# Two routings with the mask ahead of the weights, identity products in TensorE's waits, and halved first weight requests

### What is the reference?

```python
qkv = h @ w_in                                        # first block: 1024 x 3072
q, k, v = jnp.split(qkv, 3, axis=-1)
...
def hier_moe(h, w_rg, b_rg, w_re, b_re, w_gate, w_up, w_down):
    g_logits = (t @ w_rg) + b_rg
    g_prob = jax.nn.softmax(g_logits, axis=-1)
    g_idx = jnp.argmax(g_logits, axis=-1)
    g_w = jnp.take_along_axis(g_prob, g_idx[:, None], axis=-1)
    e_logits = jnp.einsum('td,dge->tge', t, w_re) + b_re
    e_sel = jnp.take_along_axis(e_logits, g_idx[:, None, None], axis=1)[:, 0]
    top_v, top_i = lax.top_k(e_sel, EXPERT_TOP_K)
    top_w = jax.nn.softmax(top_v, axis=-1)
    ...                                               # gates = one-hot of the group x (g_w x weights of the two)
    hid = jax.nn.silu(jnp.einsum('td,edf->tef', t, w_gate)) * jnp.einsum('td,edf->tef', t, w_up)
    y = jnp.einsum('tef,efd->td', hid * gates[:, :, None], w_down)
```

### Which lines change?

The router's logits of both token tiles go to one PSUM bank, and one addition of the bias takes both. In both routings VectorE computes the mask as soon as the two experts are known, then the shifts for the exponentials; the places are taken up with 4096 added where the mask is zero, so that the slot comparison needs no product with the mask, and one comparison over all experts and tiles (`slots_equal`) gives the first one-hot. The weights, the gate table, the other rounds' tables and the gated one-hot come behind it. In the loops over experts the plain one-hot is one comparison too. `keep_busy` issues products of the identity matrix into PSUM that nothing reads, at six places. Of the first attention weights, cells 0, 2 and 4 are requested in halves of 256 columns: the first halves, then the rows of small vectors, then the second halves.

```diff
+        def keep_busy(pe, bank, count):
+            for _ in range(count):
+                pe.matmul(bank[:, P:2 * P], ident[:, :], ident[:, :], start=True, stop=True)
...
+        def slots_equal(v, out_, pos, col, n, slots):
+            ids = slot_ids[:, 0:slots].unsqueeze(1).unsqueeze(1).broadcast_to((P, NT, n, slots))
+            return v.tensor_tensor(out_.rearrange("p t (e s) -> p t e s", e=n), ids, slot_table(pos, col, n, slots), ALU.is_equal)
...
-                last = pe.matmul(ps[t][:, 0:4 + ne], part_logits[:, t * P:(t + 1) * P], unused[:, 0:4 + ne], start=True, stop=True)
+                last = pe.matmul(logits_of(ps[0], 4 + ne)[:, t, :], part_logits[:, t * P:(t + 1) * P], unused[:, 0:4 + ne], start=True, stop=True)
...
+        def load_attn_half(sp, i, half):
+            o = half * 256
+            sp.dma_start(cell(i)[:, :, o:o + 256], w_cols(inp["attn_w_in"][0], i * 512 + o, i * 512 + o + 256)).then_inc(
+                sem(f"m1_loaded{i}" if half == 0 else f"m1_late{i}"), 16)
...
-            load_attn(sp, (0, 2))
+            for i in (0, 2, 4):
+                load_attn_half(sp, i, 0)
...
-            load_attn(sp, (4,))
+            for i in (0, 2, 4):
+                load_attn_half(sp, i, 1)
...
+                        if h == 2:
+                            pe.wait_ge(sem(f"m1_late{2 * w}"), 16)
...
+            keep_busy(pe, ps[4], 17)
             hT_tensor(pe, 1, 1)
...
                 def route_tensor(pe):
+                    keep_busy(pe, ps[4], 9 if k == 0 else 12)
                     pe.wait_ge(sem("masked"), k + 1)
...
                     first_max(e2, EP, v2, m2, oh2)
+                    v_step(v.tensor_tensor(em_, oh1, oh2, ALU.add))
+                    spread(mask, em_).then_inc(sem("masked"), 1)
+                    v.tensor_tensor(gs, G, per(gm, NG), ALU.subtract).then_inc(sem("g_shifted"), 1)
                     v.tensor_tensor(d12, v2, v1, ALU.subtract).then_inc(sem("d12"), 1)
+                    v.wait_ge(sem("masked"), k + 1)
+                    v_step(v.tensor_scalar(left_out, mask[:, :, 0:ne], -FAR, FAR, ALU.mult, ALU.add))
+                    v.wait_ge(sem("places"), k + 1)
+                    v_step(v.tensor_tensor(pos[:, :, 0:ne], ps[1][:, 0:NT * ne].rearrange("p (t n) -> p t n", t=NT), left_out, ALU.add))
+                    slots_equal(v, first_oh, pos, 0, 2, SLOTS).then_inc(sem("oh_first0"), 1)
                     v.wait_ge(sem("g_exp"), k + 1)
...
-                    v_step(v.tensor_tensor(em_, oh1, oh2, ALU.add))
...
-                    pair_slots(v, tmp[:, 1024:1280], pos, mask).then_inc(sem(f"oh_first{k}"), 1)
...
-                    pair_slots(v, tmp[:, 1280:1536], pos, gate).then_inc(sem(f"oh_done{k}"), 1)
...
-                    quad_slots(v, oh, mask, 4 * it + 4)
+                    slots_equal(v, oh, pos, 4 * it + 4, 4, QSLOTS)
...
+                keep_busy(pe, out_ps[0], 7)
...
                 hT_tensor(pe, 2, 0)
+                keep_busy(pe, ps[7], 2)
                 hT_tensor(pe, 2, 1)
+                keep_busy(pe, ps[0], 2)
                 hT_wait(pe, 2)
```

More of the change, by code:

```diff
@@ L68, in build @@
             rows_0 qk_psum colsB_psum qk_out att_a att_aT_psum v_out att_aT colsB_done att_av att_o att_biased o_normed
-            oT_psum oT_done_v oT_done_a y1_x sig_c lam_sums lam_exp att_max att_exp o_ms o_root ada_chain g_psum g_out""".split()
+            oT_psum oT_done_v oT_done_a y1_x sig_c lam_sums lam_exp att_max att_exp o_ms o_root ada_chain g_psum g_out m1_late0 m1_late2 m1_late4""".split()
         STAGE = """
@@ L80, in build @@
             i_inner_out i_across i_across_out i_solved i_solved_out i_turned i_map_m i_exp_g i_turned_out i_mdone i_end
-            state_zero state_psum state gated sa_psum y_out modc2_psum modc2_out y_var y_root""".split()
+            state_zero state_psum state gated sa_psum y_out modc2_psum modc2_out y_var y_root y_sq y_centred y_normed""".split()
         LAST = """
@@ L448, in router_pick, with logits_of, slot_table, slots_times @@
             ins.then_inc(sem("router_pick"), 1)
+        FAR = 4096.0
+        def logits_of(bank, n):
+            return bank[:, 0:P].rearrange("p (t n) -> p t n", t=NT)[:, :, 0:n]
+        def slot_table(tab, col, n, slots):
+            cols = tab[:, :, col:col + n] if isinstance(col, int) else tab[:, :, bass.ds(col, n)]
+            return cols.unsqueeze(3).broadcast_to((P, NT, n, slots))
+        def slots_equal(v, out_, pos, col, n, slots):
+            ids = slot_ids[:, 0:slots].unsqueeze(1).unsqueeze(1).broadcast_to((P, NT, n, slots))
+            return v.tensor_tensor(out_.rearrange("p t (e s) -> p t e s", e=n), ids, slot_table(pos, col, n, slots), ALU.is_equal)
+        def slots_times(v, out_, oh, gate, col, n, slots):
+            return v.tensor_tensor(out_.rearrange("p t (e s) -> p t e s", e=n), oh.rearrange("p t (e s) -> p t e s", e=n),
+                                   slot_table(gate, col, n, slots), ALU.mult)
         def router_tensor(pe, k, ne):
@@ L687, in project_v @@
                             pe.wait_ge(sem(f"m1_loaded{4 + h // 4}"), 16)
+                        if h == 2:
+                            pe.wait_ge(sem("m1_late4"), 16)
                         if h:
@@ L915, in clear_router @@
         def clear_router(pool, k, ne):
-            pool.memset(router_w(ne), 0.0).then_inc(sem("router_clear"), 1)
+            pool.memset(tmp[:, 2048:2560 + NG], 0.0).then_inc(sem("router_clear"), 1)
         def load_router(sp, k, wg, we, bg, be):
@@ L1104, in build @@
         quad_oh = tmp[:, 1024:1280].rearrange("p (t n) -> p t n", t=NT)
[L1106 to L1113, removed]
         def route(k, ne, has_bg):
@@ L1140, in route @@
             esel, e2, oh1, oh2, ew, em_ = [t2(NT, EP) for _ in range(6)]
-            cnt, thr, rf = t2(ne), t2(4), t2(4)
+            cnt, thr, rf, left_out = t2(ne), t2(4), t2(4), t2(NT, ne)
+            first_oh = tmp[:, 1024:1280].rearrange("p (t n) -> p t n", t=NT)
+            first_ohw = tmp[:, 1280:1536].rearrange("p (t n) -> p t n", t=NT)
             def per(a, n):
@@ L1168, in route_vector @@
                 def route_vector(v):
-                    v_step(v.memset(pos, 0.0))
-                    v_step(v.memset(mask, 0.0))
+                    v_step(v.memset(pos, FAR))
                     v_step(v.memset(gate, 0.0))
@@ L1173, in route_vector @@
                     v.wait_ge(sem("logits"), k + 1)
[L1174 to L1179, removed]
+                    v_step(v.tensor_tensor(L, logits_of(ps[0], NR), bias.unsqueeze(1).broadcast_to((P, NT, NR)), ALU.add))
                     G = L[:, :, 0:NG]
@@ L1189, in first_max, with spread @@
                         v_step(v.tensor_tensor(oh, oh, per(best, n), ALU.is_equal))
+                    def spread(dst, src):
+                        return v.tensor_tensor(dst[:, :, 0:ne].rearrange("p t (g e) -> p t g e", g=NG),
+                                               ohg.unsqueeze(3).broadcast_to((P, NT, NG, EP)),
+                                               src.unsqueeze(2).broadcast_to((P, NT, NG, EP)), ALU.mult)
                     first_max(G, NG, gm, em, ohg)
-                    v.tensor_tensor(gs, G, per(gm, NG), ALU.subtract).then_inc(sem("g_shifted"), 1)
                     v_step(v.tensor_tensor(prod, E4, ohg.unsqueeze(3).broadcast_to((P, NT, NG, EP)), ALU.mult))
@@ L1209, in route_vector @@
                     v_step(v.tensor_tensor(ew, oh1, oh2, ALU.add))
[L1210 to L1218, removed]
+                    v_step(spread(gate, ew))
+                    v.wait_ge(sem("oh_first0"), 1)
+                    slots_times(v, first_ohw, first_oh, gate, 0, 2, SLOTS).then_inc(sem("oh_done0"), 1)
                     for q in range(1, ROUNDS):
-                        v.tensor_copy(mask[:, :, q * ne:(q + 1) * ne], mask[:, :, 0:ne])
                         v.tensor_copy(gate[:, :, q * ne:(q + 1) * ne], gate[:, :, 0:ne])
[L1222 to L1228, removed]
+                        v.tensor_scalar(pos[:, :, q * ne:(q + 1) * ne], pos[:, :, 0:ne], -float(q * SLOTS), None, ALU.add)
+                    gate_add(v, 1, 2)
                     v_step(v.tensor_reduce(cnt[:, 0:1], ps[1][:, 2 * ne:3 * ne], X, ALU.max))
-                    pair_slots(v, tmp[:, 1024:1280], pos, mask).then_inc(sem(f"oh_first{k}"), 1)
                     for q in range(1, ROUNDS):
@@ L1492, in route_quads @@
             esel, e2, oh1, oh2, ew, em_ = [t2(NT, EP) for _ in range(6)]
-            cnt, thr, rf, first_slot = t2(1), t2(QROUNDS), t2(1), t2(QROUNDS)
+            cnt, thr, rf, first_slot, left_out = t2(1), t2(QROUNDS), t2(1), t2(QROUNDS), t2(NT, ne)
+            table_slot = mask[:, 0, ne:ne + QROUNDS]
             def per(a, n):
@@ L1505, in route_pool @@
                     pool.wait_ge(sem("branch_out"), 8)
-                    pool.memset(pos, 0.0).then_inc(sem("prio"), 1)
-                    pool.memset(mask, 0.0).then_inc(sem("prio"), 1)
```

(44 more changed lines are left out.)

### What did one profiled run look like?

How to read it: one execution, slowest core, us unless ns; L and a number is a source line. 1 busy time by engine, 2 the same in 40 slices (tenths; PEclk the granted TensorE clock), 3 DMA queues, 4 the chain that set the end, 5 groups by cost and what they waited for, 6 DMA issues and landing times.

```text
span 1273.5 us, 15357 instructions
## 1 busy us (share of the span) xinstructions
PE 1030.2 (81%) x6055; PEld 597.4 (47%) x6055; DVE 464.8 (36%) x1147; ACT 234.7 (18%) x576; POOL 41.7 (3%) x93
## 2 busy tenths in 40 slices
PE   4899996999999989988999999695464747474647
PEld 1788844444344437766788685541221213131213
DVE  1469836232221256975953462521010101010211
ACT  2233302111111131324511100220101011010101
POOL 0000000000000010100101400000000000000000
PEclk9999897999999989989999999797877868786878
DMA  9785956999999999313213236879999999999997
GB/s 370 257 338 199 378 193 258 372 430 427 427 428 428 428 354 400 122 67 108 92 38 141 101 104 266 350 297 426 425 422 425 420 428 419 431 421 428 420 427 294
DMA packets 76926, 406.12 MB, mean 319 GB/s; under 512 B 18665, under 2 KB 20006, under 8 KB 54216
## 3 DMA queue, kind: packets, MB, share of 16 engines
q1 hardware_dynamic: 76872, 405.38, 78.8%
HBM read 403.14 MB, written 2.23 MB: 318 GB/s over the span
## 4 chain that ended last, share of the span: by engine, by line
PE 56%; DMA 30%; DVE 8%; SPq 3%; issue 2%; ACT 1%; POOL 0%; DVEq 0%
DMA ring<-in_expert_w_gate 8%; PE ps L1714 7%; DMA side<-in_expert_w_up 6%; DMA ring<-in_expert_w_up 6%; PE ps L1306 5%; DMA side<-in_expert_w_down 5%; PE ps L678 4%; PE ps L2770 3%; PE ps L1722 3%; PE ps L1991 3%; DMA side<-in_expert_w_gate 2%; PE ps L691 2%; DMA ring<-in_expert_w_down 2%; PE ps L3251 2%; PE ps L988 2%; PE ps L1360 2%
## 5 line engine op out<-in xcount | busy, mean ns | idle before, releaser
L1306 PE MATMUL ps<-ring,hT_sb 128*32 128x512 f32 x672 | 127.7, 737 | 161.6 <-DMA ring<-in_expert_w_gate 53.6
L1306 PEld LDWEIGHTS ps<-ring,hT_sb 128*32 128x32 f32 x672 | 32.8, 132 | 251.0 <-issue 251.0
L1714 PE MATMUL ps<-ring,hT_sb 128*64 128x512 f32 x448 | 114.6, 602 | 2.8 <-DMA ring<-in_expert_w_gate 2.7
L1447 DVE TENSOR_TENSOR tmp<-ps,tmp 128x512 f32<-128x512 f32 x8 | 5.5, 692 | 189.6 <-ACT tmp L1435 189.6
L678 PE MATMUL ps<-hT_sb,ring 128*128 128x256 f32 x256 | 62.2, 394 | 2.7 <-DVE hT_sb L414 2.7
L1306 PE MATMUL ps<-side,hT_sb 128*32 128x512 f32 x224 | 63.0, 726 | 0.0
L1714 PEld LDWEIGHTS ps<-ring,hT_sb 128*64 128x64 f32 x448 | 35.6, 139 | 55.5 <-issue 55.4
L1426 ACT ACTIVATE hT_sb<-ps,modc 128x128 f32<-128x128 f32 x72 | 27.1, 456 | 184.9 <-PE ps L1287 184.9
L1991 PE MATMUL ps<-hT_sb,ring 128*128 128x256 f32 (+1 forms) x240 | 59.4, 403 | 0.0
L1722 PE MATMUL ps<-ring,tmp 128*64 128x512 f32 x256 | 56.7, 595 | 0.0
L678 PEld LDWEIGHTS ps<-hT_sb,ring 128*128 128x128 f32 x256 | 48.1, 195 | 13.8 <-issue 4.6
(11 more groups left out here) (535 smaller groups left out, 1620.2 us busy)
## 6 DMA issues: line engine op xcount, KB each, us to landing
ring<-in_expert_w_gate SPq DMA_DIRECT2D x12, 4096.0 KB, 20.6
ring<-in_expert_w_up SPq DMA_DIRECT2D x12, 4096.0 KB, 31.6
ring<-in_expert_w_down SPq DMA_DIRECT2D x22, 2048.0 KB, 18.0
ring<-in_expert_w_up SPq DMA_DIRECT2D x16, 2048.0 KB, 16.7
ring<-in_expert_w_down SPq DMA_DIRECT2D x7, 4096.0 KB, 20.1
ring<-in_expert_w_gate SPq DMA_DIRECT2D x12, 2048.0 KB, 18.3
side<-in_ada_w SPq DMA_DIRECT2D x20, 1024.0 KB, 6.3
ring<-in_w_in SPq DMA_DIRECT2D x9, 2048.0 KB, 11.2
```

Source lines behind the costliest of these rows:

```text
L1306: last = pe.matmul(bank[es, :], xg[:, c, es], w[e][:, c, :], start=(c == 0), stop=(c == KC - 1))
L1714: last = pe.matmul(bank[e * SLOTS:(e + 1) * SLOTS, :], xg[:, c, e * SLOTS:(e + 1) * SLOTS], dst(e, j, par)[:, c, :], start=(c == 0), stop= ...
```

### How long did it take before?

| what | value |
|---|---|
| median of 3 runs | 1276.04 us (1274.27 to 1285.02) |
| the profiled execution's own time | 1275.19 us |
| its span | 1273.5 us |
| TensorE matmul busy | 1030.2 us (81%) |
| VectorE busy | 464.8 us (36%) |
| ScalarE busy | 234.7 us (18%) |
| moved by DMA | 406.12 MB, mean 319 GB/s |
| chain that ended last | PE 56%, DMA 30%, DVE 8%, SyncE's queue 3% |

### What was predicted before the run?

Three stretches were taken to bound the kernel where changed: TensorE's front wait for value weights and the two routings. With products ahead of the second block's projections, 3 + 6 + 5 + 1 = 15 us, so 1261 us, range 1253 to 1270.

### What happened to the run time?

The edit saved 1.5% of the run time.

The changed kernel takes 1260.84 us (median of 4 runs, 1259.97 to 1261.15) where the kernel before took 1276.86 us in the same set of runs; the ratio is 0.985, with a 95% interval of 0.9812 to 0.9887 (the two medians alone give 0.987). The kernel before scatters: of its 33 runs in this study 13 lie between 1281.9 and 1285.1 us and 20 between 1274.3 and 1278.3 us (where the clock is listed, its mean is 0.897 in the former and 0.903 in the latter), while the 23 runs of kernels with the new order of the routings show no such upper group.

What follows compares the result with a forecast made beforehand.

Steps and rivals of the forecast that it cites:

- Front: TensorE's 3.10 us wait for the value weights after its first projection goes through half requests; 3 us taken off.
- First routing: Shorter VectorE chain, gather and count products in the first block's routing: 6 us less, some 7 at best.
- the terms named (2.1, 0.3, 1, 2.6 and 1.5 us): First routing: weights' arithmetic and mask 2.1, merged additions 0.3, positions and comparison 1, gather 2.6, count products about 1.5 us.
- if the identity products hold it high, 2.6 us go: First gather: 6.22 us against 3.57 later, blamed on TensorE's low clock after its wait; holding the clock saves 2.6 us.
- the 6 us are passed on whole: First block's expert stage: bound by expert weights, yet transfers also wait for TensorE (share 0.17 in 216 to 223 us).
- Second routing: Could free 8 us; transfers bound the stage behind, only their gap closes, 4.5 us plus about 1 around; 5 us taken.
- The products ahead of the second block's projections: A few identity products ahead of the second block's projections, put at 1 us gained.
- The feared overrun of the identity products at the low clock: Identity products at low clock outlast TensorE's waits; with slower half requests, 1284 us; slower by over 1% given 0.05.
- The halved rows: Front: half requests' rows, half as long, move slower and delay conditioning weights some 12 us; with the overrun, 1284 us.

### Why was the prediction right?

The forecast was 1261 us, and 1260.84 us were measured. The main cause is the new order of the two routings with the one comparison: with it alone, without identity products and half requests, the kernel took 1268.68 us, 8.2 us less than the 1276.86 us before, and its trace has the two routings 8.8 us shorter, of 11.8 us for the whole change. The identity products on top of it brought 5.9 us more (1262.77 us), the half requests on top of both the last 1.9 us. In another sequence the parts weigh differently: without the identity products the changed kernel took 1264.74 us, so that they were worth 3.9 us there; added alone to the kernel before they gave 3.9 us, half requests alone 2.8 us. The mechanism was right, but that the sum came out to 0.2 us is luck: several terms were off and the errors cancelled.

- Front: the prediction took off the whole 3.10 us for which TensorE waited for the value weights. The wait is gone, and 2.65 us were found up to the first normalisation; the projection ahead took 0.6 us longer in this trace (9.59 for 8.96 us, granted clock 0.50 in 34 to 38 us where it had been 0.62). A bound not foreseen lies just behind: four small vectors stand behind the second halves in the queue, and VectorE's first softmax needs them. The changed kernel did not wait for it, but with the half requests alone TensorE waited 1.9 us there, and without the identity products 2.9 us.
- First routing, 6 us forecast, though the terms named (2.1, 0.3, 1, 2.6 and 1.5 us) add up to 7.5 us; 5.43 us were won up to the end of the gate projection. The mask came 2.16 us earlier after the logits (2.4 forecast), the count products fell from 2.37 to 1.34 us (a gain of 1.03, 1.5 forecast), places to one-hot won 0.86 us (1 forecast), and the transposes and the router won 0.54 us, of which nothing had been said. The step that failed is "if the identity products hold it high, 2.6 us go": the gather went only from 6.22 to 5.38 us. The count products still ran at the full clock; it fell in the wait of 0.82 us behind them, and the gather began at 0.50 and had a mean of 0.70. Identity products where the change puts them do not settle this: with none at all the gather took 5.27 us, and with the same products, the same routing and whole requests at the front it took 3.84 us, at the full clock throughout. What decides between these stays open. With four identity products put between counts and gather, both gathers ran at the full clock (3.66 and 3.71 us), and the kernel took 1256.93 us.
- The prediction held that the 6 us are passed on whole, since the transfers wait for TensorE too. That held in part: the rest of the first block's experts took 1.57 us longer than in the trace before. Over the eight traces (before, changed and six variants) that stretch took 231.3 to 233.7 us and did not follow the lead with which it began: 231.29 us in the kernel before, 231.25 us in the one with four more products ahead of each gather, which had the greatest lead. What moves it stays open.
- Second routing: the prediction had 8 us freed, held that only a gap of 4.5 and about 1 us in the transfers behind it can be closed, and took 5 us. 6.34 us were freed and 6.07 kept. Fewer were freed, as this gather too only went from 6.66 to 5.47 us, and the gap had been read too small. Against the 424 GB/s that the stage moves behind it, the kernel before moved 362, 95, 315 and 375 GB/s in the 6.65, 7.01, 3.85 and 19.14 us from the gather on. That is room for 9.6 us, by (424 - rate) x length / 424 summed; the idle share of the transfer engines gives 7.3 us for the same four stretches. The changed kernel leaves 3.3 us of it by the same sum. With four more products ahead of the gather 1.55 us more were won up to its end and still came through: from there that stage took 435.8 to 436.2 us in all eight traces.
- The products ahead of the second block's projections, 1 us forecast; the stretch is 2.02 us shorter. The projections took 13.97 us in all four traces with products, and 15.56, 16.18 and 16.05 us in three without; but a fourth without products also had 13.97. So this part is not the products' alone in every execution. Another 0.64 us, of which nothing had been said, lie between the projections and the second routing.
- The feared overrun of the identity products at the low clock did not happen: they ran at the full clock (1.00 in 186.6 to 191.1 us), the seventeen ended 0.70 us before the tile that they wait for, the twelve 0.24 us before the mask. The halved rows did move more slowly, 350 GB/s in 26 to 30 us where whole rows moved 388, but TensorE's waits for the conditioning weights did not grow (11.1 us up to 190 us before, 9.8 us in the changed kernel).

The Trainium skill, "TensorE: Matmul & The Clock Gate", section "What's actually happening", says that "the default state is throttled, and activity releases the throttle", and that where a change of clock falls differs from run to run. The traces agree as far as they go: one and the same projection code took 13.97 us in one kernel without identity products and 16.05 us in another. The Trainium skill, "VectorE: DVE Perf Modes", section "The TRN2 errata — SBUF-src ops pay a fixed extra latency per instruction", says that many small tiles pay a cost that a large one pays once. The trace agrees: in the second routing eight comparisons of 32 columns, which also multiplied by the mask, took 1.75 us, one of 256 columns without that 0.44 us.

### What carries over to other kernels?

In a chain of short dependent steps, look for what the next engine needs first, put all else behind it, and make one instruction of several small ones; in two routings that gave 8.8 us. If TensorE's waits are filled, fill the last one ahead of the product that matters too: four cheap products placed right ahead of each gather were worth another 3.9 us, where those that ended further ahead left three of the four gathers traced at a mean clock of about 0.70. Judge the room of a transfer-bound stage by its GB/s against the rate at its limit, over all stretches in which it falls short, and not only by the one gap that stands out.

### What did the runs show of the hardware?

TensorE's clock can fall after a short wait, and also inside a stretch in which the engine is busy. In the first routing of the changed kernel the engine did 2.17 us of identity products, stood 0.67 us, did five count products of 16 columns in 1.3 us at the full clock (2.4 GHz) and stood 0.82 us; the clock fell in that last wait, and the gather began at the half clock (1.2 GHz). In its second routing, after waits of 0.24 and 0.85 us, the gather began at the full clock, which fell about 1 us later. Windows of the changed kernel, the last wait and the start of the first gather, then the start of the second:

```profile
201.50:202.30 0.80, 0.01 (x1) 0.01 (x1) 0.68 (x3) 0.00 (x0) 0.00 (x0) 0.91 0.94 389
202.30:203.00 0.70, 0.70 (x3) 0.70 (x4) 0.56 (x5) 0.00 (x0) 0.00 (x0) 0.50 1.05 445
```

```profile
808.70:809.50 0.80, 0.80 (x7) 0.80 (x8) 0.66 (x5) 0.00 (x0) 0.00 (x0) 1.00 0.98 410
809.50:810.00 0.50, 0.50 (x6) 0.50 (x5) 0.40 (x4) 0.00 (x0) 0.00 (x0) 0.72 1.02 426
810.00:811.00 1.00, 1.00 (x7) 1.00 (x6) 0.83 (x6) 0.00 (x0) 0.00 (x0) 0.50 1.00 418
```

With the same products and whole requests at the front, TensorE stood 0.67 and 0.81 us in the first routing, and the clock stayed at the full level through the gather (3.84 us). So the same products and waits led to a cold gather in one trace and to a warm one in another. With four identity products in the last wait (1.14 us in the timeline) the clock stayed at 2.4 GHz through both gathers of the trace.

A single cold stretch on the critical path can cost as much as a step of the change. In the trace of the kernel with half requests alone, an execution of 1281.2 us, the stretch between the two blocks' projections and the second routing is 4.8 us longer than before. The windows of that trace have the clock at 0.50 in 606 to 612 us, where the kernel before had 1.00 in the same stage; five products there took 2.33 us instead of 1.27:

```profile
606.00:612.00 6.00, 6.00 (x18) 4.51 (x18) 4.62 (x11) 3.34 (x10) 0.00 (x0) 0.50 0.42 161
```

In how many executions this stretch is cold, one trace of each kernel cannot show.
